# Token tiles in three groups instead of two, in a transformer layer with gathered experts

## The chip, the cores and the metric

One core of one Trainium2 chip. The metric is the device time of one launch in microseconds, the median of several runs.

## The reference

One layer over 512 tokens of width 1,024, in float32: two kinds of attention with a relative bias, an output product, then for every token 8 heads of 16 experts, each a row of 1,024 numbers gathered from `peer_u` and one from `peer_v`.

```python
def reference(x, w_in, w_out, ...):
    h = rms_norm(x, norm_mix_g)
    proj = h @ w_in
    o_diff = diff_attention(...)   # 4 heads, two causal softmax maps each
    o_nsa = nsa_attention(...)     # 8 heads: compressed, selected and window keys
    x = x + concat([o_diff, o_nsa]) @ w_out
    x = x + peer_ffn(rms_norm(x, norm_ffn_g), ...)
    return rms_norm(x, final_norm_g)

def peer_ffn(...):                 # 8 heads, top 16 of 128 x 128 keys
    q = (xc @ w_q).reshape(...)
    s = einsum('chpk,hpnk->chpn', q, sub_keys)
    ...                            # top 16 per half, then top 16 of the 256 sums
    h = gelu(einsum('cd,chkd->chk', xc, u[e]))
    return einsum('chk,chkd->cd', gate * h, v[e])
```

## The kernel before

The 512 tokens are four tiles of 128. A first stage projects all tiles; then come attention, output product and norm of group 0 (tiles 0 and 1), with nothing gathered. After that run 32 expert units, one for each tile and head: GpSimd issues 16 gathers of 128 rows (512 KB each) from `peer_u` and 16 from `peer_v` into rings of 8 buffers, VectorE takes the dot products with u, TensorE adds 12 of the 16 v rows by diagonal weights and VectorE the other 4. Units 0 to 15 belong to tiles 0 and 1, units 16 to 31 to tiles 2 and 3; two neighbouring units are the same head for two tiles, share its query weights, and are prepared two units ahead. The dense work of tiles 2 and 3 is cut into steps that are placed between the experts of units 0 to 13 (`PLACES`).

Of the kernel before, what the change touches and what calls it, by code (L numbers as in the profile page):

```python
# [23 lines left out]
ALU = mybir.AluOpType  # L24
# [3 lines left out]
P = 128  # L28
# [22 lines left out]
NG = 2  # L51
GT = NT // NG
GU = PH * GT
NU = NG * GU
# [45 lines left out]

def attention_units():


    units, m, ends = [], 0, []
    for g in range(NG):
        tiles = range(GT * g, GT * g + GT)
# [9 lines left out]
        heads = [(h, br) for h in range(NH) for br in (1, 2)]  # L116
        order = [(h, br, i) for i in tiles for h, br in heads] if g == 0 else [(h, br, i) for h, br in heads for i in tiles]
        for h, br, i in order:
            units.append(("att", i, br, h, m, 1))
            m += 1  # L120
        ends.append(len(units))
    return units, m, ends


def build_layer(nc, A, out):
    ctx = ExitStack()
    with ctx:
# [49 lines left out]
        bias0 = [at(80, 8, GT * P), at(36, N_BIAS - 8, GT * P)]  # L177
# [5 lines left out]
        sp0 = at(182, SP0, GT * P)  # L183
        wide = at(164, KD, 2 * P + 3 * NH)

        mixT = [at(116, KD, GT * P), at(80, KD, GT * P)]
        wo = [at(132, KD, D), at(36, KD, D)]
# [3 lines left out]
        hx = [at(164, GT, D), at(68, GT, D)]  # L191
        hxT = at(172, KD, GT * P)
# [53 lines left out]
        s_wo = [sem(f"s_wo{g}") for g in range(NG)]  # L246
        s_bias0 = sem("s_bias0")
# [59 lines left out]
        for q, (name, _) in enumerate(pieces):  # L307
            if name in ("vv", "dv0", "dv1"):
                jobs += [(name, q, c) for c in range(GT)]
                values += [(name, q, c) for c in range(GT, NT)]  # L310
            else:
                jobs += [(name, q, c) for c in range(2)]
# [7 lines left out]
        LATE_PARTS = (range(0, 2), range(2, 4), range(4, 6), (6,), (7,))  # L320
# [52 lines left out]

        def grp(n):
            return 0 if n < ends[0] else 1
# [24 lines left out]
        bias_heads = list(range(N_BIAS))  # L400

        def bias_units(hb):
            return [n for n in range(ends[0], ends[1]) if units[n][0] != "cmp"
                    and (units[n][3] if units[n][0] == "diff" else DH + units[n][3]) == hb]
# [4 lines left out]
        POST = [5, 8]  # L409
        SUBLN = 15  # L410

        RT_GROUP, RT_SUBLN, RT_FFN = 1 + GT, 2, 3
        RT_FINAL = 2 + NG * RT_GROUP
        SOFTMAX, COMBINE, TURN, TURNED, SUM, OUT = 0, 1, 2, 3, 4, 5
        LATE = [{SOFTMAX: 0, COMBINE: 1, TURN: 2, TURNED: 2, SUM: 3, OUT: 4},
                {SOFTMAX: 1, COMBINE: 2, TURN: 3, TURNED: 3, SUM: 4, OUT: 5}]

        def attention_steps(g):
            return ends[g] - (ends[g - 1] if g else 0) + LATE[g][OUT]
# [4 lines left out]
        def unit_at(g, s, stage):  # L424

            n = (ends[g - 1] if g else 0) + s - (LATE[g][stage] if stage is not None else 0)
            return n if (ends[g - 1] if g else 0) <= n < ends[g] else None


        T_MIX = (30, LATE[0][OUT] + GT * DH + 2 * GT + 2 * NH)  # L430
        T_GATES = len(LATE_PARTS) * GT + 1
        T_OUT = T_MIX[1] + 1
        OUT_PARTS = (range(0, 3), range(3, 6), range(6, KD))
        T_NORM = T_OUT + 2 * len(OUT_PARTS)
        T_HX = (T_NORM + 3, T_NORM + 4)
        T_HEAD = ends[0] + 1
        T_PREPARE = attention_steps(0) - 1
        TILE0_UNITS = T_MIX[1] - LATE[0][OUT]
        assert units[TILE0_UNITS - 1][1] == 0 and units[TILE0_UNITS][1] == 1 and T_HX[1] < T_HEAD < T_PREPARE
        assert T_MIX[0] >= len(LATE_PARTS) * len(values) and T_MIX[0] > SUBLN + GT * DH + GT * DH // 2  # L440
# [3 lines left out]
        SIX, FIVE, FOUR, THREE = (1, 3, 6, 9, 12, 14), (2, 5, 8, 11, 14), (3, 7, 11, 14), (4, 9, 14)  # L444
        PLACES = [(14,), (6, 12), FOUR, FIVE, FOUR, FIVE, FOUR, SIX, FIVE, SIX, FIVE, SIX, THREE, (9,)]
        places, left = {}, dense_steps(1)
        for n in range(GU - 2):
            for j in PLACES[n]:
                if left:
                    places[(n, j)] = dense_steps(1) - left  # L450
                    left -= 1
        assert not left
# [4 lines left out]
        def _(sy):  # L457
# [19 lines left out]
            for q, (name, parts) in enumerate(pieces):  # L477
# [14 lines left out]
                if q == 6:  # L492
                    sy.wait_ge(s_bcopy, 32)
                    load(bias0[0], skewed(0, 8, GT * P), s_bias0)
                    load(bias0[1], skewed(8, N_BIAS - 8, GT * P), s_bias0)
# [23 lines left out]
            def step_of(n):  # L519

                return n - ends[0] + LATE[1][SOFTMAX]

            where = {s: n * TOPK + j for (n, j), s in places.items()}
            events = []
            for hb in bias_heads:
                free = step_of(bias_units(hb - 2)[-1]) if hb >= 2 else None
                events.append((where[free] if hb >= 2 else -1, 0, hb))
            for k in range(1, NG * PH):
                events.append((2 * (k - 1) * TOPK - 2 * TOPK + KD, 1, k))
            last_step = step_of(ends[1] - 1)  # L530
            events.append((where[last_step + LATE[1][OUT] - LATE[1][SOFTMAX]], 2, 0))
            for key, kind, k in sorted(events):
                if key >= GU * TOPK - 2 * TOPK:
                    continue
                if kind == 0:
                    if k == 0:
                        sy.wait_ge(s_sm, M1)
                    if k >= 2:
                        m = units[bias_units(k - 2)[-1]]
                        sy.wait_ge(s_sm, m[4] + m[5])  # L540
                    load(bias1[:, k % 2:k % 2 + 1, :], skewed(k, 1, SEQ), s_bias1[k % 2])
                elif kind == 1:
                    sy.wait_ge(s_qT_ps, k)
                    load_head(k)
                else:
                    sy.wait_ge(s_mx, ends[1])
                    load(wo[1], wo_d, s_wo[1])
            rest = [k for key, kind, k in sorted(events) if kind == 1 and key >= GU * TOPK - 2 * TOPK]
            sy.wait_ge(s_mx, ends[1])
            load(g_fin, A["final_norm_g"].partition_broadcast(P), s_gfin)  # L550
            for k in rest:
                sy.wait_ge(s_qT_ps, k)
                load_head(k)
# [6 lines left out]
        def _(g):  # L560
# [43 lines left out]
            def unit(n, slot):  # L604
# [25 lines left out]
        def _(act):  # L630
# [24 lines left out]
            def gate_exponentials(g, j):  # L655

                wait_evacuated(act, j)
                wait_evacuated(act, j + 1)
                v = gates[:, GT * g:GT * (g + 1), :]
                act.activation(v, v, ACT.Exp, scale=-1.0).then_inc(s_gx, 1)  # L660

            for j in range(0, J_LATE, 2):
# [3 lines left out]
                if j == J_CMP + 2:  # L666
                    act.wait_ge(s_cmp_ps, 1)
                    copy(kcmpT[0:64, :], ps[4][0:64, 0:2 * N_CMP], 0.5)
                    copy(kcmpT[64:128, :], ps[4][64:128, 0:2 * N_CMP], 0.5)
                    copy(vcmp[0:N_CMP, :, :], ps[5][0:N_CMP, 0:2 * HD].rearrange("p (a d) -> p a d", a=2),  # L670
                         0.5).then_inc(s_cmp, 1)

                    gate_exponentials(0, J_VV)
                    act.wait_ge(s_lx, 1)
                    act.activation(stat[:, 10:12], stat[:, 8:10], ACT.Exp).then_inc(s_le, 1)
                act.wait_ge(s_pj, j + 1)
                evacuate(copy, s_evA, j)

# [23 lines left out]
            def first_head(a):  # L702

                if a == 0:
                    act.wait_ge(s_skT_ps, 1)
                    copy(sk_T, ps[3][:, 256:512].rearrange("p (a n) -> p a n", a=2), 1.0).then_inc(s_skT, 1)
                act.wait_ge(s_qT_ps if a else s_q0_ps, 1)
                copy(qT[:, :, a * P:(a + 1) * P], ps[2].rearrange("p (a n) -> p a n", a=2)[:, :, a * P:(a + 1) * P],
                     1.0).then_inc(s_qT if a else s_q0, 1)

            def head(k):
# [4 lines left out]
                copy(qT, ps[2].rearrange("p (a n) -> p a n", a=2), 1.0).then_inc(s_qT, 1)  # L716
# [12 lines left out]
            def mix_columns(a, c, bank):  # L729

                act.wait_ge(s_mixT_ps, 2 * a + c + 1)
                act.activation(mixT[0][:, 4 * c:4 * c + 4, a * P:(a + 1) * P], bank.rearrange("p (a n) -> p a n", a=4),
                               ACT.Copy, scale=cols[:, 40:41] if c == 0 else 1.0).then_inc(s_mixT, 1)

            def square_tile(g, a):

                act.wait_ge(s_x2, 2 * GT * g + 2 * a + 2)
                square_sum(x[:, GT * g + a, :], D, 16 + a)
                root(stat[:, 24 + a:25 + a], ss[:, 16 + a:17 + a], D)

            def hx_columns(g, a, c, bank):

                act.wait_ge(s_hxT_ps, 2 * GT * g + 2 * a + c + 1)
# [837 lines left out]
```

## Time and profile before

| | |
|---|---|
| time, median of 3 (us) | 1878.65 (1860.24 to 1880.36) |
| the profiled execution's own time / span of its trace (us) | one of 1880.36, 1860.24, 1878.65 / 1887.9 |
| VectorE / TensorE / GpSimd busy | 1293.8 / 1396.2 / 1146.3 us |
| `peer_u` and `peer_v` gathers | 512 and 512, 6.5 us each from issue to landing |
| loads of `peer_w_q` (a head's query weights) | 16, 1,024 KB each, 11.1 us to landing; 128 KB of sub-keys with each |
| loads of `w_out` | 2, 4,096 KB each, 20.3 us |
| loads of the bias | 12 of 256 KB for tiles 2 and 3, 6.3 us |
| first gather issued | 317.8 us |

The span runs from the first to the last record of the trace. DMA share is the mean busy share of the 16 DMA engines. A busy share is an average; what ends a wait is read from the stage in question.

### The profile page before, as it was taken

How to read it: one execution, taken by the hardware profiler on the slowest of the kernel's cores; microseconds unless marked ns; L12 is line 12 of the kernel's file. 1: busy time of each engine (PE TensorE's matmuls, PEld its weight loads, DVE VectorE, ACT ScalarE, POOL GpSimd, SP SyncE). 2: the span in 40 equal slices, each digit the busy share in tenths (PEclk: the TensorE clock that was granted, in tenths of full speed). 3: DMA queues.
4: the chain of work that ended last, by engine and by line, in shares of the span. 5: the costliest groups of instructions: out<-in, count | busy, mean ns of one | idle time of the engine just before them, and what ended most of it. 6: DMA issues, size and time to landing. Idle time of an engine off the chain costs nothing. (4 is left out here: it accounts for less than half of the span.)

```text
span 1887.9 us, 17151 instructions
## 1 busy us (share of the span) xinstructions
PE 1396.2 (74%) x4009; PEld 727.1 (39%) x4009; DVE 1293.8 (69%) x3250; ACT 323.1 (17%) x964; POOL 1146.3 (61%) x1036
## 2 busy tenths in 40 slices
PE   7999997557797979796967575757566657675566
PEld 3466755423454535453433232323232323232222
DVE  1103435798898898984787878687877776777763
ACT  3002323112212322221121010101010101010002
POOL 0000002657677777675577777777777777777773
PEclk9999678778888889797988887878787888788888
DMA  7723002989989999999799999999999999999997
GB/s 254 190 64 137 1 1 74 384 304 367 338 308 402 370 408 349 380 345 409 277 366 371 394 369 381 358 372 369 387 361 371 350 371 351 370 371 357 360 377 259
DMA packets 202347, 595.98 MB, mean 316 GB/s; under 512 B 28464, under 2 KB 66009, under 8 KB 202118
## 3 DMA queue, kind: packets, MB, share of 16 engines
q0 software_dynamic: 147456, 536.94, 75.5%
q1 hardware_dynamic: 54790, 57.98, 9.5%
q8 instruction: 29, 0.48, 0.1%
q14 instruction: 72, 0.59, 0.1%
HBM read 592.19 MB, written 6.06 MB: 317 GB/s over the span
## 5 line engine op out<-in xcount | busy, mean ns | idle before, releaser
L1153 PE MATMUL bank<-arena 128*128 128x512 f32 x1536 | 818.9, 680 | 346.9 <-DMA arena<-in_peer_v,eidx 140.0
L578 POOL DMA_INDIRECT arena<-in_peer_u,eidx x512 | 576.0, 1125 | 538.6 <-DVE eidx L1373 315.5
L1453 DVE CUSTOM_DVE_ANT_0 arena<-arena 128x1024 f32<-128x1024 f32 x512 | 608.7, 1223 | 171.0 <-DMA arena<-in_peer_u,eidx 163.7
L578 POOL DMA_INDIRECT arena<-in_peer_v,eidx x512 | 568.8, 1111 | 185.0 <-issue 142.9
L1153 PEld LDWEIGHTS bank<-arena 128*128 128x128 f32 x1536 | 319.0, 217 | 781.2 <-issue 654.0
L632 ACT ACTIVATE arena<-bank 128x256 f32<-128x256 f32 (+6 forms) x183 | 79.9, 444 | 729.5 <-PE bank L952 189.1
L1459 DVE SCALAR_TENSOR_TENSOR arena<-arena,wgt 128x1024 f32<-128x1024 f32 x128 | 165.1, 1290 | 17.9 <-DMA arena<-in_peer_v,eidx 16.9
L1054 PE MATMUL bank<-arena 128*128 128x256 f32 x480 | 124.3, 401 | 0.0
L817 ACT ACTIVATE arena<-arena,wgt 128x128 f32<-128x128 f32 x384 | 115.7, 387 | 21.1 <-DVE wgt L1479 19.9
L1054 PEld LDWEIGHTS bank<-arena 128*128 128x128 f32 x480 | 97.3, 206 | 42.1 <-issue 31.1
L882 PE MATMUL bank<-arena 128*128 128x512 f32 x256 | 110.4, 593 | 1.1 <-ACT arena L654 1.1
L972 PE MATMUL bank<-arena 128*128 128x64 f32 (+1 forms) x400 | 67.2, 308 | 58.9 <-DVE arena L1323 37.3
L1278 DVE CUSTOM_DVE_ANT_0 arena<-bank,arena 128x384 f32<-128x384 f32 (+3 forms) x96 | 46.8, 487 | 65.7 <-PE bank L934 54.1
L972 PEld LDWEIGHTS bank<-arena 128*128 128x128 f32 x400 | 64.3, 233 | 62.4 <-issue 57.6
L726 ACT ACTIVATE eg<-cv,ncv 128x16 f32<-128x16 f32 x32 | 9.8, 306 | 402.4 <-DVE ncv L1362 402.4
L882 PEld LDWEIGHTS bank<-arena 128*128 128x128 f32 x256 | 48.5, 190 | 61.6 <-issue 60.3
L995 PE MATMUL bank<-arena 128*128 128x512 f32 x128 | 59.8, 618 | 10.6 <-DMA arena<-in_w_out 9.8
L688 ACT ACTIVATE arena<-arena,nmax 128x384 f32<-128x384 f32 (+3 forms) x96 | 53.4, 556 | 70.7 <-DVE nmax L1280 70.5
L934 PE MATMUL bank<-arena 64*128 64x128 f32 (+3 forms) x128 | 64.1, 590 | 0.0
L880 PE MATMUL bank<-arena 128*128 128x256 f32 (+1 forms) x192 | 61.2, 462 | 0.0
L1197 DVE COPY arena<-bank 128x128 f32<-128x128 f32 (+4 forms) x15 | 6.3, 442 | 76.5 <-PE bank L882 54.9
L811 ACT ACTIVATE th<-gel 128x16 f32<-128x16 f32 x32 | 6.9, 215 | 261.7 <-DVE gel L1471 261.7
(148 smaller groups left out, 1017.6 us busy)
## 6 DMA issues: line engine op xcount, KB each, us to landing
arena<-in_peer_w_q SPq DMA_DIRECT2D x16, 1024.0 KB, 11.1
arena<-in_w_out SPq DMA_DIRECT2D x2, 4096.0 KB, 20.3
arena<-in_peer_u,eidx POOLq DMA_INDIRECT x512, 6.5
arena<-in_peer_v,eidx POOLq DMA_INDIRECT x512, 6.5
arena<-in_w_in SPq DMA_DIRECT2D x7, 1024.0 KB, 5.4
bias_copies<-bias_rows SPq DMA_DIRECT2D x1, 3840.0 KB
arena<-bias_copies SPq DMA_DIRECT2D x12, 256.0 KB, 6.3
arena<-in_x SPq DMA_DIRECT2D x4, 512.0 KB, 5.3
```

The costliest lines, as they stand in the source:

```text
L578: g.indirect_dma_start(ring[:, j % RING, :], None, table, bass.IndirectOffsetOnAxis(eidx[:, slot, j:j + 1], 0)).then_inc(sems[j % RING], 16)
L632: return act.activation(o, i, ACT.Copy, scale=scale)
L817: act.activation(diag[:, pe_rows(j), :], ident, ACT.Copy, scale=wgt[:, slot % 2, j:j + 1]).then_inc(s_dg, 1)
L880: ins = mm(b[:, 0:n], hT[:, k, c * P:(c + 1) * P], w[:, k, 0:n], start=st, stop=en)
L882: ins = mm(b[:, :], w[:, k, c * P:(c + 1) * P], hT[:, k, :], start=st, stop=en)
L934: ins = mm(b[:, 0:P * (i + 1)], nqT[r, c, i * P:(i + 1) * P], keys[r, 0:P * (i + 1)], start=True, stop=True)
L972: ins = mm(o, pt[:, n % 2, kt * P:(kt + 1) * P], v, start=kt == 0, stop=kt == i)
L995: ins = mm(bank[:, :], mixT[g][:, k, a * P:(a + 1) * P], wo[g][:, k, c * 512:(c + 1) * 512], start=k == 0, stop=k == KD - 1)
L1054: ins = mm(ps[2][:, c * GT * P:(c + 1) * GT * P], wq[:, i, c * P:(c + 1) * P], hxT[:, i, :], start=i == 0, stop=i == KD - 1)
L1153: ins = mm(ps[c][:, :], diag[:, pe_rows(j), :], v_ring[:, j % RING, c * 512:(c + 1) * 512], start=j == 0, stop=j == TOPK - 2)
L1453: v.tensor_tensor_reduce(r, r, hx[t // GT][:, t % GT, :], 1.0, 0.0, ALU.mult, ALU.add, hdot[:, slot % 2, j:j + 1]).then_inc(s_dot, 1)
L1459: v.scalar_tensor_tensor(x[:, t, :], v_ring[:, j % RING, :], wgt[:, slot % 2, j:j + 1], x[:, t, :], ALU.mult, ALU.add).then_inc(s_vdv, 1)
```

## The change

Tiles form three groups, {0}, {1} and {2, 3}. Only tile 0's attention is done ahead of the units. Tile 1's dense work is placed in units 0 to 5, that of tiles 2 and 3 in units 6 to 13. Units 0 to 7 are the heads of tile 0, 8 to 15 those of tile 1, 16 to 31 alternate between tiles 2 and 3. So a head's weights are loaded and its query product is done for each of tiles 0 and 1 (128 columns), and once for tiles 2 and 3 (256). `w_out` is loaded again for tile 1, in eight chunks through three buffers, and the bias again for its heads.

```diff
-NG = 2
-GT = NT // NG
-GU = PH * GT
-NU = NG * GU
+GROUPS = ((0,), (1,), (2, 3))
+NG = len(GROUPS)
+GT = 2
+GROUP_OF = [g for g, tiles in enumerate(GROUPS) for _ in tiles]
+FIRST_UNIT = [PH * tiles[0] for tiles in GROUPS]
+FIRST_HEAD = [PH * g for g in range(NG)]
+NU = PH * NT
+GU = FIRST_UNIT[NG - 1]
...
+def tile_of(n):
+    return n // PH if n < GU else GROUPS[NG - 1][n % 2]
+
+def head_of(n):
+    return n if n < GU else FIRST_HEAD[NG - 1] + (n - GU) // 2
...
-        LATE_PARTS = (range(0, 2), range(2, 4), range(4, 6), (6,), (7,))
+        LATE_PARTS = (range(0, 4), range(4, KD))
...
+        SIX, SEVEN, EIGHT = (1, 4, 6, 9, 11, 14), (1, 3, 6, 8, 10, 12, 14), (0, 2, 4, 6, 8, 10, 12, 14)
+        PLACES = {1: [SIX, SEVEN, SEVEN, SEVEN, SEVEN, SEVEN],
+                  2: [SEVEN, SEVEN, SEVEN, SEVEN, EIGHT, EIGHT, SEVEN, SEVEN]}
+        places = {}
+        for g in range(1, NG):
+            slots = [(n, j) for n, js in enumerate(PLACES[g], FIRST_UNIT[g] - 2 - (len(PLACES[g]))) for j in js]
...
+            def load_bias(b):
+                g, hb = bias_loads[b]
+                w = bias_width(g)
+                load(bias1[:, b % 2:b % 2 + 1, SEQ - w:SEQ], skewed(hb, 1, w), s_bias1[b % 2])
+
+            def load_chunk(k):
+                load(wo_chunk[k % 3], wo_d[:, k, :], s_chunk[k % 3])
...
                 for j in range(TOPK):
                     if first and j == 4:
-                        g.wait_ge(s_wo_ps, 2 * GT)
+                        g.wait_ge(s_wo_ps, 2)
                         turn()
...
+            def chunk_product(k):
+
+                pe.wait_ge(s_chunk[k % 3], 16 * (k // 3 + 1))
+                for c in range(2):
+                    ins = mm(ps[6 + c][:, :], mixT[1][:, k, :], wo_chunk[k % 3][:, c * 512:(c + 1) * 512],
+                             start=k == 0, stop=k == KD - 1)
...
-                if prep and slot % 2 == 0:
+                start_head = prep and (g < NG - 1 or slot % 2 == 0)
...
+                if start_head:
                     head_start(k, n + 2)
                 for j in range(TOPK):
-                    if prep and slot % 2 == 0:
+                    if start_head:
                         for part in HEAD_PARTS.get(j, ()):
-                            head_part(part)
+                            head_part(part, g)
...
+            def early_head(k):
+
+                head_start(k, k if k else None)
+                for part in range(KD):
+                    head_part(part, 0)
+                scores(k, k, k, P)
```

## Rows read from the trace of the kernel before

**Rows 1.** Timeline of TensorE: start us, us, engine, line, operation; first output products.

```profile
261.55 1.17 PE L995 MATMUL bank<-arena 128*128 128x512 f32 x1
...
307.93 1.55 PE L995 MATMUL bank<-arena 128*128 128x512 f32 x3 [0.83 <-ACT arena L732]
```

**Rows 2.** Busy time by stretch: start, dense units, and units without dense work.

```profile
core 0: us, PE busy (x) PEld busy (x) DVE busy (x) ACT busy (x) POOL busy (x), PEclk, DMA share, GB/s
300.00:320.00 20.00, 18.23 (x76) 11.04 (x75) 9.69 (x37) 2.16 (x5) 1.93 (x2) 0.98 0.03 5
320.00:340.00 20.00, 11.01 (x49) 8.87 (x47) 10.70 (x24) 6.37 (x11) 15.56 (x15) 0.71 0.94 333
560.00:640.00 80.00, 66.81 (x215) 37.24 (x213) 72.72 (x182) 19.27 (x67) 62.03 (x57) 0.87 1.00 386
1250.00:1500.00 250.00, 165.80 (x377) 78.11 (x376) 188.68 (x419) 26.04 (x89) 194.38 (x170) 0.81 0.98 365
```

**Rows 3.** Page, part 3: DMA queues with packets, MB and share of 16 engines.

```profile
q0 software_dynamic: 147456, 536.94, 75.5%
q1 hardware_dynamic: 54790, 57.98, 9.5%
```

More of the change, by code:

```diff
@@ L98, in pe_rows @@
     return j - j // 4
+def tile_of(n):
+    return n // PH if n < GU else GROUPS[NG - 1][n % 2]
+def head_of(n):
+    return n if n < GU else FIRST_HEAD[NG - 1] + (n - GU) // 2
 def attention_units():
     units, m, ends = [], 0, []
-    for g in range(NG):
-        tiles = range(GT * g, GT * g + GT)
+    for tiles in GROUPS:
         for h in range(DH):
@@ L114, in attention_units @@
                 m += 1
[L116 to L120, printed above, removed]
+        for h in range(NH):
+            for br in (1, 2):
+                for i in tiles:
+                    units.append(("att", i, br, h, m, 1))
+                    m += 1
         ends.append(len(units))
@@ L246, in build_layer @@
         s_wo = [sem(f"s_wo{g}") for g in range(NG)]
+        s_chunk = [sem(f"s_chunk{b}") for b in range(3)]
+        s_chunk_mm = sem("s_chunk_mm")
         s_bias0 = sem("s_bias0")
@@ L308, in build_layer @@
             if name in ("vv", "dv0", "dv1"):
-                jobs += [(name, q, c) for c in range(GT)]
-                values += [(name, q, c) for c in range(GT, NT)]
+                jobs += [(name, q, c) for c in GROUPS[0]]
+                values += [(name, q, c) for c in range(len(GROUPS[0]), NT)]
             else:
@@ L372, in build_layer, with first_of @@
         M1 = units[ends[0]][4]
+        def first_of(g):
+            return ends[g - 1] if g else 0
         def grp(n):
@@ L397, in head_rows, with bias_width, bias_units @@
             return slice(64 * half, 64 * half + 64), h % GROUP
-        bias_heads = list(range(N_BIAS))
-        def bias_units(hb):
-            return [n for n in range(ends[0], ends[1]) if units[n][0] != "cmp"
+        bias_loads = [(g, hb) for g in range(1, NG) for hb in range(N_BIAS)]
+        def bias_width(g):
+            return P * (GROUPS[g][-1] + 1)
+        def bias_units(g, hb):
+            return [n for n in range(ends[g - 1], ends[g]) if units[n][0] != "cmp"
                     and (units[n][3] if units[n][0] == "diff" else DH + units[n][3]) == hb]
[L409 to L413, printed above, removed]
+        POST = [9, 13, 9]
         SOFTMAX, COMBINE, TURN, TURNED, SUM, OUT = 0, 1, 2, 3, 4, 5
-        LATE = [{SOFTMAX: 0, COMBINE: 1, TURN: 2, TURNED: 2, SUM: 3, OUT: 4},
-                {SOFTMAX: 1, COMBINE: 2, TURN: 3, TURNED: 3, SUM: 4, OUT: 5}]
+        LATE = [{SOFTMAX: 0, COMBINE: 1, TURN: 2, TURNED: 2, SUM: 3, OUT: 4}] + \
+               [{SOFTMAX: 1, COMBINE: 2, TURN: 3, TURNED: 3, SUM: 4, OUT: 5}] * (NG - 1)
+        SUBLN = [len(tiles) * DH + LATE[g][OUT] + 2 for g, tiles in enumerate(GROUPS)]
+        RT_SUBLN, RT_FFN, roots = [], [], 1
+        for tiles in GROUPS:
+            RT_SUBLN.append(roots + 1)
+            roots += 1
+            for _ in tiles:
+                RT_FFN.append(roots + 1)
+                roots += 1
+        RT_FINAL = roots + 1
         def attention_steps(g):
-            return ends[g] - (ends[g - 1] if g else 0) + LATE[g][OUT]
+            return ends[g] - first_of(g) + LATE[g][OUT]
         def dense_steps(g):
@@ L424, in unit_at @@
         def unit_at(g, s, stage):
[L426 to L452, printed above, removed]
+            n = first_of(g) + s - (LATE[g][stage] if stage is not None else 0)
+            return n if first_of(g) <= n < ends[g] else None
+        T_GATES = len(LATE_PARTS) * (NT - 1) + 1
+        assert len(LATE_PARTS) * len(values) <= attention_steps(0)
+        SIX, SEVEN, EIGHT = (1, 4, 6, 9, 11, 14), (1, 3, 6, 8, 10, 12, 14), (0, 2, 4, 6, 8, 10, 12, 14)
[4 more added lines that the diff above has]
+            slots = [(n, j) for n, js in enumerate(PLACES[g], FIRST_UNIT[g] - 2 - (len(PLACES[g]))) for j in js]
+            assert len(slots) >= dense_steps(g), (g, len(slots), dense_steps(g))
+            for step_no, at_place in enumerate(slots[:dense_steps(g)]):
+                places[at_place] = (g, step_no)
+        where = {gs: n * TOPK + j for (n, j), gs in places.items()}
         block = ctx.enter_context(nc.Block())
@@ new lines, in load_chunk @@
+            def load_chunk(k):
+                load(wo_chunk[k % 3], wo_d[:, k, :], s_chunk[k % 3])
+            BIAS, HEAD, CHUNK, OUTPUT = range(4)
+            events = [(-1, BIAS, 0), (-1, BIAS, 1)]
+            for b in range(2, len(bias_loads)):
+                if bias_loads[b][0] > bias_loads[b - 2][0]:
+                    free = where[(1, attention_steps(1) + 10)]
+                else:
+                    g, hb = bias_loads[b - 2]
+                    free = where[(g, bias_units(g, hb)[-1] - first_of(g) + LATE[g][SOFTMAX])]
+                events.append((free, BIAS, b))
@@ L538, in _ @@
+            for k in range(1, NG * PH):
+                unit_of_head = k if k < GU else GU + 2 * (k - GU)
+                events.append((max((unit_of_head - 3) * TOPK + J_SCORES, -1), HEAD, k))
+            for k in range(KD):
+                events.append((where[(1, attention_steps(1) + max(k - 2, 0))], CHUNK, k))
+            events.append((where[(2, attention_steps(2) - 1)], OUTPUT, 0))
+            for key, kind, k in sorted(events):
+                if kind == BIAS:
                     if k >= 2:
-                        m = units[bias_units(k - 2)[-1]]
+                        m = units[bias_units(*bias_loads[k - 2])[-1]]
@@ L548, in _ @@
[L548 to L553, printed above, removed]
+                elif kind == CHUNK:
+                    if k == 0:
+                        sy.wait_ge(s_mx, ends[1])
+                    if k >= 3:
+                        sy.wait_ge(s_chunk_mm, k - 2)
+                    load_chunk(k)
+                else:
+                    sy.wait_ge(s_mx, ends[2])
+                    load(wo[2], wo_d, s_wo[2])
+                    load(g_fin, A["final_norm_g"].partition_broadcast(P), s_gfin)
@@ L654, in _, with gate_exponentials @@
                 act.activation(hT[:, k, :], ps[k % 4][:, :], ACT.Copy, scale=cols[:, k:k + 1]).then_inc(s_ht, 1)
[L655 to L659, printed above, removed]
+            def gate_exponentials(first, last, j):
+                for t in range(first, last):
+                    wait_evacuated(act, j + t - first)
+                v = gates[:, first:last, :]
                 act.activation(v, v, ACT.Exp, scale=-1.0).then_inc(s_gx, 1)
@@ L700, in turned_maps, with head @@
                     copy(pt[:, n % 2, 0:P * (i + 1)], b[:, 0:P * (i + 1)], 1.0).then_inc(s_pt, 1)
[L702 to L711, printed above, removed]
+            def head(k, w):
                 act.wait_ge(s_skT_ps, k + 1)
@@ L769, in step @@
                         evacuate(copy, s_evA, j)
-                    if 0 <= s - SUBLN < GT * DH:
-                        act.wait_ge(s_mx, (ends[g - 1] if g else 0) + GT * DH)
-                        a, h = divmod(s - SUBLN, DH)
-                        square_sum(mix[:, a, h * P:h * P + P], P, 8 + a * DH + h)
-                        if s - SUBLN == GT * DH - 1:
-                            root(stat[:, 16:24], ss[:, 8:16], P)
-                    if g == 0:
-                        beside(s)
+                    if 0 <= s - SUBLN[g] < gt * DH:
+                        act.wait_ge(s_mx, first_of(g) + gt * DH)
+                        a, h = divmod(s - SUBLN[g], DH)
+                        square_sum(mix[:, GROUPS[g][a] % 2, h * P:h * P + P], P, 8 + a * DH + h)
+                        if s - SUBLN[g] == gt * DH - 1:
+                            root(stat[:, 16:16 + gt * DH], ss[:, 8:8 + gt * DH], P)
@@ L779, in step @@
+                    if g == 0 and s == T_GATES:
+                        gate_exponentials(1, NT, J_LATE)
                     return
                 s -= attention_steps(g)
+                if s < gt:
+                    for c in range(2):
+                        mix_columns(g, s, c)
                 if g == 0:
-                    if s == 0:
+                    if s == 3:
+                        square_tile(0)
+                    elif s == 5:
                         for c in range(2):
-                            mix_columns(1, c, ps[4 + c])
-                    elif s == 3:
-                        square_tile(g, 1)
-                    elif s == 4:
-                        for c in range(2):
-                            hx_columns(g, 1, c, ps[4 + c])
-                        first_head(1)
-                        scores(1)
-                elif s == 0:
-                    for k in range(0, KD, 2):
-                        act.wait_ge(s_mixT_ps, g * KD // 2 + k // 2 + 1)
-                        act.activation(mixT[g][:, k:k + 2, :], ps[4 + k // 2 % 2].rearrange("p (a n) -> p a n", a=2),
-                                       ACT.Copy, scale=cols[:, 40:41] if k < DH else 1.0).then_inc(s_mixT, 1)
-                elif s in (3, 5):
-                    square_tile(g, int(s == 5))
-                elif s == 7:
-                    for a in range(GT):
@@ new lines, in step @@
+                            hx_columns(0, 0, c)
+                elif g == 1:
+                    if s == 9:
+                        square_tile(1)
+                    elif s == 11:
+                        for c in range(2):
+                            hx_columns(1, 0, c)
+                else:
+                    if s in (4, 6):
+                        square_tile(GROUPS[g][s // 2 - 2])
+                    elif s in (6, 8):
+                        pass
+                    if s in (7, 8):
@@ L818, in weights, with unit @@
                                        scale=wgt[:, slot % 2, j:j + 1]).then_inc(s_dg, 1)
-            def unit(n, slot, k, dense, prep):
+            def unit(n, slot, k, w, dense, prep):
                 for j in range(TOPK):
                     if prep and j == J_SCORES:
-                        if slot % 2 == 0:
-                            head(k)
+                        if w == P or slot % 2 == 0:
+                            head(k, w)
                         scores(n + 2)
                     if dense and (n, j) in places:
-                        step(1, places[(n, j)])
+                        step(*places[(n, j)])
                     if dense and (n, j) == PREPARE_2:
@@ L833, in unit @@
                 weights(n, slot)
+            head(0, P)
+            scores(0)
             gate_exps(0, 0)
+            head(1, P)
+            scores(1)
             gate_exps(1, 1)
             for n in range(GU):
-                unit(n, n % 4, n // 2 + 1, True, True)
+                unit(n, n % 4, head_of(n + 2), P if n + 2 < GU else GT * P, True, True)
             with act.Fori(GU // 4, NU // 4 - 1) as quad:
                 for s in range(4):
-                    unit(quad * 4 + s, s, quad * 2 + (s // 2 + 1), False, True)
+                    unit(quad * 4 + s, s, quad * 2 + (s // 2 + head_of(GU + 2) - GU // 2), GT * P, False, True)
             for n in range(NU - 4, NU):
-                unit(n, n % 4, n // 2 + 1, False, n < NU - 2)
+                unit(n, n % 4, head_of(n + 2) if n < NU - 2 else None, GT * P, False, n < NU - 2)
             for t in range(NT):
-                act.wait_ge(s_acc, GU * (t // GT) + GU - GT + t % GT + 1)
+                act.wait_ge(s_acc, max(n for n in range(NU) if tile_of(n) == t) + 1)
                 square_sum(x[:, t, :], D, 28 + t)
@@ L973, in sums @@
                 ins.then_inc(s_pv, 1)
-            def turn_mix(g):
-                for k in range(0, KD, 2):
-                    c = k // 2
-                    if c >= 2:
-                        pe.wait_ge(s_mixT, g * KD // 2 + c - 1)
-                    for b in range(2):
-                        for a in range(GT):
-                            ins = transpose(ps[4 + c % 2][:, (b * GT + a) * P:(b * GT + a + 1) * P],
-                                            mix[:, a, (k + b) * P:(k + b + 1) * P], ident)
-                    ins.then_inc(s_mixT_ps, 1)
@@ L1000, in turn_hx_half, with out_product @@
-            def turn_hx_half(g, a, c, bank):
+            def out_product(g, a, c):
+                for k in range(KD):
+                    ins = mm(ps[6 + c][:, :], mixT[g][:, k, a * P:(a + 1) * P], wo[g][:, k, c * 512:(c + 1) * 512],
+                             start=k == 0, stop=k == KD - 1)
+                ins.then_inc(s_wo_ps, 1)
+            def chunk_product(k):
+                pe.wait_ge(s_chunk[k % 3], 16 * (k // 3 + 1))
+                for c in range(2):
+                    ins = mm(ps[6 + c][:, :], mixT[1][:, k, :], wo_chunk[k % 3][:, c * 512:(c + 1) * 512],
+                             start=k == 0, stop=k == KD - 1)
+                    if k == KD - 1:
+                        ins.then_inc(s_wo_ps, 1)
+                if k < KD - 3:
+                    ins.then_inc(s_chunk_mm, 1)
@@ L1057, in head_part, with scores @@
                     ins.then_inc(s_qT_ps, 1)
-            def scores(n, slot, k):
-                if slot % 2 == 0:
+            def scores(n, slot, k, w):
+                if w == P or slot % 2 == 0:
                     pe.wait_ge(s_skT, k + 1)
-                    if isinstance(n, int) and n == 0:
-                        pe.wait_ge(s_q0, 1)
-                    else:
-                        pe.wait_ge(s_qT, k + 1)
-                else:
-                    if isinstance(n, int) and n == 1:
-                        pe.wait_ge(s_qT, 1)
+                    pe.wait_ge(s_qT, k + 1)
+                else:
                     pe.wait_ge(s_sc, n)
+                a = 0 if w == P else slot % 2
                 for c in range(2):
-                    ins = mm(ps[3][:, c * P:(c + 1) * P], qT[:, c, slot % 2 * P:(slot % 2 + 1) * P], sk_T[:, c, :],
+                    ins = mm(ps[3][:, c * P:(c + 1) * P], qT[:, c, a * P:(a + 1) * P], sk_T[:, c, :],
                              start=True, stop=True)
                 ins.then_inc(s_sc_ps, 1)
-            def first_head(a):
-                pe.wait_ge(s_hxT, 2 * a + 2)
-                if a == 0:
-                    head_start(0, None)
-                for c in range(2):
-                    for i in range(KD):
-                        ins = mm(ps[2][:, (c * GT + a) * P:(c * GT + a + 1) * P], wq[:, i, c * P:(c + 1) * P],
-                                 hxT[:, i, a * P:(a + 1) * P], start=i == 0, stop=i == KD - 1)
-                ins.then_inc(s_qT_ps if a else s_q0_ps, 1)
-                scores(a, a, 0)
+            def early_head(k):
[3 more added lines that the diff above has]
+                scores(k, k, k, P)
             def step(g, s):
+                gt = len(GROUPS[g])
                 if s < attention_steps(g):
@@ L1094, in step @@
                         sums(n)
-                    if g == 1 and (n := unit_at(g, s, None)) is not None:
+                    if g > 0 and (n := unit_at(g, s, None)) is not None:
+                        if g == 2 and n == ends[1]:
+                            pe.wait_ge(s_hxT, 2 * GROUPS[1][0] + 2)
                         products(n)
@@ L1100, in step @@
                 s -= attention_steps(g)
-                if g == 0:
-                    if s == 0:
-                        pe.wait_ge(s_mx, ends[0])
+                if s < gt:
+                    if s == 0:
+                        pe.wait_ge(s_mx, ends[g])
+                    pe.wait_ge(s_nrm, GROUPS[g][s] + 1)
+                    for c in range(2):
+                        if s:
+                            pe.wait_ge(s_mixT, 2 * GROUPS[g][0] + c + 1)
+                        turn_mix_half(g, s, c)
@@ L1104, in step @@
+                if g == 0:
+                    if s in (1, 2):
+                        if s == 1:
+                            pe.wait_ge(s_mixT, 2)
+                            pe.wait_ge(s_wo[0], 16)
+                        out_product(0, 0, s - 1)
+                    elif s == 5:
+                        pe.wait_ge(s_hx, 1)
                         for c in range(2):
-                            turn_mix_half(1, c, ps[4 + c])
-                    elif s in (1, 2):
+                            turn_hx_half(0, 0, c)
+                elif g == 1:
+                    if 1 <= s < 1 + KD:
@@ L1107, in step @@
                         if s == 1:
[L1108 to L1131 removed]
+                            pe.wait_ge(s_mixT, 2 * GROUPS[1][0] + 2)
@@ new lines, in step @@
+                        chunk_product(s - 1)
+                    elif s == 11:
+                        pe.wait_ge(s_hx, GROUPS[1][0] + 1)
+                        for c in range(2):
+                            turn_hx_half(1, 0, c)
+                else:
+                    if 2 <= s < 6:
+                        a, c = divmod(s - 2, 2)
+                        t = GROUPS[g][a]
+                        if s == 2:
+                            pe.wait_ge(s_mixT, 2 * GROUPS[g][-1] + 2)
+                            pe.wait_ge(s_wo[g], 16)
+                        if a == 1:
+                            pe.wait_ge(s_x2, 2 * GROUPS[g][0] + c + 1)
+                        out_product(g, a, c)
+                    elif s in (7, 8):
+                        a = s - 7
+                        pe.wait_ge(s_hx, GROUPS[g][a] + 1)
@@ L1260, in softmax_in @@
                 hb = h if kind == "diff" else DH + h
-                if kind != "cmp" and n >= ends[0] and n == bias_units(hb)[0]:
-                    dve.wait_ge(s_bias1[hb % 2], 16 * (hb // 2 + 1))
+                g = GROUP_OF[i]
+                if kind != "cmp" and g > 0:
+                    lb = bias_loads.index((g, hb))
+                    if n == bias_units(g, hb)[0]:
+                        dve.wait_ge(s_bias1[lb % 2], 16 * (lb // 2 + 1))
                 for m in range(m0, m0 + nm):
@@ L1426, in step @@
                             ins.then_inc(s_nrm, 1)
-                    if g == 0:
-                        beside(s)
+                    if g == 0 and s == T_GATES:
+                        output_gates(1)
                     return
@@ L1432, in step, with hx_of @@
                     if s in (1, 2):
-                        add_out(0, 1, s - 1, ps[5 + s])
-                    elif s == 3:
-                        norm_tile(0, 1)
-                    return
-                if s in (3, 6):
-                    norm_tile(g, int(s == 6))
-                if 1 <= s < 5:
-                    a, c = divmod(s - 1, 2)
-                    add_out(g, a, c, ps[6 + c])
+                        add_out(0, s - 1)
+                    elif s == 4:
+                        norm_tile(0, 0)
+                elif g == 1:
+                    if s == 9:
+                        add_out(1, 0)
+                        add_out(1, 1)
+                    elif s == 10:
+                        norm_tile(1, 0)
+                else:
+                    if 3 <= s < 7:
+                        add_out(GROUPS[g][(s - 3) // 2], (s - 3) % 2)
+                    if s in (5, 7):
+                        norm_tile(g, (s - 5) // 2)
             for s in range(dense_steps(0)):
                 step(0, s)
-            dve.wait_ge(s_hx, GT)
+            prepare(0, 0)
+            dve.wait_ge(s_hx, 1)
             weigh = Steps(dve, s_wc)
+            def hx_of(t):
+                return hx[GROUP_OF[t]][:, t - GROUPS[GROUP_OF[t]][0], :]
             def dot(n, slot, t, j):
@@ L1452, in dot @@
                 r = u_ring[:, j % RING, :]
-                v.tensor_tensor_reduce(r, r, hx[t // GT][:, t % GT, :], 1.0, 0.0, ALU.mult, ALU.add,
+                v.tensor_tensor_reduce(r, r, hx_of(t), 1.0, 0.0, ALU.mult, ALU.add,
                                        hdot[:, slot % 2, j:j + 1]).then_inc(s_dot, 1)
@@ L1488, in add_sum, with unit @@
                 dve.wait_ge(s_accl, n + 1)
-            def unit(n, slot, g, before, dense, prep):
-                t = GT * g + slot % 2
-                t1, t2 = tile_before(n, slot, g, 1), tile_before(n, slot, g, 2)
+            def unit(n, slot, before, dense, prep):
+                t, t1, t2 = (tile_back(n, slot, back) for back in range(3))
                 if before == 2:
```

248 lines of the change are left out of this document (84 added, 164 removed).

## The prediction

> Once the expert units run, the kernel is bound by its DMA engines: in a stretch without dense work and in one with it they are busy for a share of 0.98 to 1.00 of the time, while VectorE is at 75% and 91% [rows 2]. Ahead of the first gather the bound is another: a chain of dense work with TensorE nearly full and the DMA engines idle [rows 2].
>
> The change takes tile 1's attention off that first chain. Tile 0's output product begins at 261.5 us and tile 1's at 307.9 [rows 1], and gathers are in full flow from about 320 [rows 2]. Without tile 1's score maps in between, I put tile 0's product at about 245. But tile 0's tail, hidden so far beside tile 1's attention, now stands alone: product, norm, turns, a whole query head, scores, top-16, an estimated 45 us. So gathers start near 290, some 30 us sooner.
>
> Against that it adds traffic while the DMA engines are full. Heads are no longer shared by tiles 0 and 1: 24 loads of 1,152 KB instead of 16. w_out is read once more (4,096 KB) and the bias of tile 1 is twelve loads of 128 KB. That is some 15.2 MB, of which about 1.2 MB lands before the gathers. Queue q1 takes 9.5% of the span for 58 MB, 3.1 us a MB, the gathers 75.5% for 537 MB, 2.65 us a MB [rows 3]; 14 MB cost 37 to 43 us. The sum is -30 + 40 = +10 us. The rest of tiles 2 and 3's dense work is packed into 8 units in place of 14, which brings VectorE near 93% but leaves DMA the limit [rows 2]; I add 2 us.
>
> The other side: if the short first group starts the gathers 55 us sooner and the denser units close the remaining DMA gaps, it ends faster, near 1,855 us.
>
> I predict 1,890 us, range 1,856 to 1,922; faster by over 1%: 0.20, within 1%: 0.43, slower by over 1%: 0.37.

## The result and the profile after

| | before | after |
|---|---|---|
| time, median of 20 runs each (us) | 1871.65 (1860.24 to 1887.75) | 1883.14 (1875.58 to 1893.81) |
| ratio, 95% interval | | 1.0062 [1.0043, 1.0082] |
| span of the profiled execution (us) | 1887.9 | 1888.8 |
| first gather issued (us) | 317.8 | 266.1 |
| HBM read | 592.2 MB | 606.6 MB |

The changed kernel is slower by 11.5 us, 0.6%. The two profiled executions differ by 0.9 us only, since the one of before (1887.9) is longer than all of its 20 timed runs; they show where time moved, and the medians show by how much the kernels differ. Every ratio here compares fast runs alone, so it need not be the quotient of the two medians beside it.

The timeline of TensorE after, where [rows 1] had 261.55 and 307.93 (columns as there):

```profile
222.08 16.36 PE L996 MATMUL bank<-arena 128*128 128x512 f32 x32 [0.69 <-ACT arena L750]
243.53 1.97 PE L1014 MATMUL bank<-arena 128*128 128x128 f32 x8 [5.09 <-DVE arena L1387]
...
246.67 5.69 PE L1041 MATMUL bank<-arena 128*128 128x128 f32 x32
```

Tile 0's output product begins at 222.08; norm, turns (L1014: transposes of the normed rows) and the first query heads (L1041) follow one after the other, and the first gather stands at 266.1.

Busy time by stretch, after, which answers to [rows 2]:

```profile
core 0: us, PE busy (x) PEld busy (x) DVE busy (x) ACT busy (x) POOL busy (x), PEclk, DMA share, GB/s
260.00:280.00 20.00, 11.60 (x64) 10.45 (x64) 12.19 (x33) 1.43 (x5) 11.16 (x10) 0.76 0.71 245
280.00:300.00 20.00, 7.14 (x24) 4.78 (x22) 17.07 (x62) 4.72 (x17) 16.04 (x14) 0.50 0.97 364
600.00:640.00 40.00, 23.05 (x85) 12.99 (x84) 30.18 (x90) 10.49 (x30) 17.62 (x18) 0.79 0.79 289
...
1250.00:1500.00 250.00, 159.60 (x354) 74.37 (x353) 190.72 (x435) 29.30 (x100) 195.96 (x173) 0.80 0.99 378
```

The gathers run 52 us sooner, but between 600 and 640 us the DMA engines are at 0.79. The queues of the page, part 3, after, against [rows 3]:

```profile
q0 software_dynamic: 147456, 536.94, 75.2%
q1 hardware_dynamic: 68150, 72.40, 11.7%
```

The added loads are 14.4 MB and some 42 us of 16 engines' time (11.7% of 1888.8 less 9.5% of 1887.9). The prediction put that on the time as a cost.

GpSimd's record shows the exchange best. First before, then after: what ended the idle time of GpSimd ahead of its gathers, in us and times. "issue" is the 0.30 us between two gathers when nothing is waited for; "eidx" is the wait for the first unit; "hdot" is a dot product that has yet to free a u buffer, "PE bank" a sum over v.

```profile
  DVE eidx L1373: 315.5, 1
  issue: 280.6, 918
  DVE hdot L1453: 71.9, 20
  PE bank L1153: 50.8, 84
  DVE arena L1459: 4.7, 1
```

```profile
  issue: 275.6, 899
  DVE eidx L1370: 263.8, 1
  DVE hdot L1450: 126.8, 29
  PE bank L1143: 63.9, 94
  DVE arena L1456: 4.7, 1
```

With the gathers' own busy time from part 5 of each page (576.0 + 568.8 us before, 564.0 + 570.6 after), GpSimd's time adds up:

| us | before | after |
|---|---|---|
| idle until the first gather | 315.5 | 263.8 |
| gather instructions | 1144.8 | 1134.6 |
| issue gaps | 280.6 | 275.6 |
| waits for dot products and sums | 127.4 | 195.4 |

52 us are gained at the start and 68 are lost in waits inside the stream, while instructions and gaps shrink by 15. The stretches between the first `peer_u` gathers of units 0, 6 and 16 and the last gather of all, taken from the start times of the gathers, show which of these belong to the change:

| us | before | after |
|---|---|---|
| first gather (unit 0) | 317.8 | 266.1 |
| units 0 to 5 | 283.4 | 284.4 |
| units 6 to 15 | 488.8 | 555.9 |
| units 16 to 31, to the last gather | 779.7 | 764.3 |

The 15.4 us that come back in the last row cannot be put down to the change: both kernels do the same work there, and in the traces of the six experiments, none of which changes that work but by extra loads or smaller gathers, the row reads 759.5 to 782.6. It is this row that makes the two spans equal. At the first gather of unit 16 the changed kernel is 16.4 us behind (1106.4 against 1090.0).

Where the 68 us of waits lie shows when the waits of GpSimd are asked for the stretch 600 to 1,100 us; before, then after:

```profile
POOL arena L578 <- issue: 88.2, 288, 0.7
POOL arena L578 <- DVE hdot L1453: 35.2, 10, 12.8
POOL arena L578 <- PE bank L1153: 23.8, 31, 4.5
```

```profile
POOL arena L606 <- DVE hdot L1450: 97.5, 20, 13.9
POOL arena L606 <- issue: 72.0, 235, 0.5
POOL arena L606 <- PE bank L1143: 30.2, 29, 4.4
```

127.7 against 59.0 us, 68.7 more: all of the added waits are in the stretch where the dense work of tiles 2 and 3 now stands in 8 units. One such wait, in the timeline of GpSimd and then of TensorE, after:

```profile
611.26 0.94 POOL L606 DMA_INDIRECT arena<-in_peer_v,eidx  x1 [0.31 <-issue]
623.49 1.14 POOL L606 DMA_INDIRECT arena<-in_peer_u,eidx  x1 [11.29 <-DVE hdot L1450]
```

```profile
605.77 0.49 PE L963 MATMUL bank<-arena 128*128 128x128 f32 x3
619.18 2.05 PE L983 MATMUL bank<-arena 128*128 128x128 f32 x8 [12.92 <-DVE arena L1310]
```

VectorE is in the preparation of a unit (its top-16 and indices) from 607.6 to 618.7 us and then in a dense step. The result (L1310) that TensorE waits for comes at 618.7, as the first operation of that step, and the next dot product at 621.5, behind it. GpSimd issues nothing for 11 us.

### The profile page after: what moved, and what is told of

Its sections match the earlier page's. It is cut to its first block and busy times, and to the rows that moved or that the text cites. A ratio compares the mean times of both kernels' runs of the same rounds, so it can differ in the third digit from the quotient of the medians.

```text
span 1888.8 us, 17718 instructions
## 1 busy us (share of the span) xinstructions
PE 1388.5 (74%) x4249; PEld 735.8 (39%) x4249; DVE 1293.9 (69%) x3251; ACT 328.0 (17%) x980; POOL 1136.0 (60%) x1036
## 3 DMA queue, kind: packets, MB, share of 16 engines
q1 hardware_dynamic: 68150, 72.40, 11.7%
## 5 line engine op out<-in xcount | busy, mean ns | idle before, releaser
L606 POOL DMA_INDIRECT arena<-in_peer_u,eidx x512 | 564.0, 1101 | 509.5 <-DVE eidx L1370 263.8
L606 POOL DMA_INDIRECT arena<-in_peer_v,eidx x512 | 570.6, 1114 | 225.3 <-issue 136.2
L1143 PEld LDWEIGHTS bank<-arena 128*128 128x128 f32 x1536 | 316.3, 218 | 737.8 <-issue 651.8
L660 ACT ACTIVATE arena<-bank 128x256 f32<-128x256 f32 (+6 forms) x198 | 83.8, 431 | 719.1 <-PE bank L963 198.9
L1041 PEld LDWEIGHTS bank<-arena 128*128 128x128 f32 x768 | 130.4, 218 | 54.8 <-issue 48.6
L1041 PE MATMUL bank<-arena 128*128 128x128 f32 (+1 forms) x768 | 150.3, 342 | 0.0
L983 PE MATMUL bank<-arena 128*128 128x64 f32 (+1 forms) x400 | 62.9, 294 | 88.3 <-DVE arena L1320 60.9
L983 PEld LDWEIGHTS bank<-arena 128*128 128x128 f32 x400 | 58.2, 215 | 92.7 <-issue 89.3
L893 PEld LDWEIGHTS bank<-arena 128*128 128x128 f32 x256 | 48.5, 190 | 61.4 <-issue 60.3
L945 PE MATMUL bank<-arena 64*128 64x128 f32 (+3 forms) x128 | 56.9, 527 | 0.0
L1191 DVE COPY arena<-bank 128x256 f32<-128x256 f32 (+4 forms) x15 | 6.3, 442 | 66.6 <-PE bank L893 55.2
L891 PE MATMUL bank<-arena 128*128 128x256 f32 (+1 forms) x192 | 47.1, 392 | 0.0
```

The source lines that it names most:

```text
L606: g.indirect_dma_start(ring[:, j % RING, :], None, table, bass.IndirectOffsetOnAxis(eidx[:, slot, j:j + 1], 0)).then_inc(sems[j % RING], 16)
L660: return act.activation(o, i, ACT.Copy, scale=scale)
L891: ins = mm(b[:, 0:n], hT[:, k, c * P:(c + 1) * P], w[:, k, 0:n], start=st, stop=en)
L893: ins = mm(b[:, :], w[:, k, c * P:(c + 1) * P], hT[:, k, :], start=st, stop=en)
L945: ins = mm(b[:, 0:P * (i + 1)], nqT[r, c, i * P:(i + 1) * P], keys[r, 0:P * (i + 1)], start=True, stop=True)
L983: ins = mm(o, pt[:, n % 2, kt * P:(kt + 1) * P], v, start=kt == 0, stop=kt == i)
```

## Experiments

**Fewer bytes in the added loads.** The first theory was the prediction's: time is lost by the traffic. The rival: it is lost by waits that the packing makes. This run is the changed kernel with 9.6 of the 14.4 added MB left out.

```diff
-                load(wq, wq_d[:, :, bass.ts(k % PH, 256)], s_wq)
+                if PH <= k < 2 * PH:
+                    load(wq[:, 0:1, :], wq_d[:, 0:1, bass.ts(k % PH, 256)], s_wq)
+                else:
+                    load(wq, wq_d[:, :, bass.ts(k % PH, 256)], s_wq)
...
-                load(wo_chunk[k % 3], wo_d[:, k, :], s_chunk[k % 3])
+                n = D if k < 3 else P
+                load(wo_chunk[k % 3][:, 0:n], wo_d[:, k, 0:n], s_chunk[k % 3])
```

> The changed kernel with every instruction and wait kept, but with fewer bytes in the loads that the change added: for heads 8 to 15 (tile 1) only one eighth of the query weights is loaded, and of w_out's chunks 3 to 7 only 128 of 1,024 columns, 9.6 MB less in all; so tile 1's later heads and output product use stale weights. Theory A (the added traffic is paid at the price of queue q1, 3.1 us a MB, since the DMA engines are the limit): some 30 us less than the changed kernel's 1883, so 1853, ratio to before about 0.990. Theory B (the loss is idle DMA time, from dense steps packed more tightly, and the added loads fill gaps): 8 us less or fewer, 1875 or more, ratio 1.002 or more.

Measured: 1878.10 us against 1877.78 before, ratio 1.0021 [0.9986, 1.0056]. From the 1.0062 of the whole change that is 0.4%, some 8 us, and the intervals overlap; the lower end of this one, 0.9986, would make it 14. The 30 us of theory A did not come.

**Only the packing, in the kernel before.**

```diff
-        SIX, FIVE, FOUR, THREE = (1, 3, 6, 9, 12, 14), (2, 5, 8, 11, 14), (3, 7, 11, 14), (4, 9, 14)
-        PLACES = [(14,), (6, 12), FOUR, FIVE, FOUR, FIVE, FOUR, SIX, FIVE, SIX, FIVE, SIX, THREE, (9,)]
+        SEVEN, EIGHT = (1, 3, 6, 8, 10, 12, 14), (0, 2, 4, 6, 8, 10, 12, 14)
+        PLACES = [()] * 6 + [SEVEN, SEVEN, SEVEN, SEVEN, EIGHT, EIGHT, SEVEN, SEVEN]
```

> The kernel before (two groups, gathers start at 318 us), with one thing changed: the dense steps of tiles 2 and 3 stand in units 6 to 13, at the places that the changed kernel gives them, instead of units 0 to 13. No byte is added. Theory A (only the traffic costs): within 4 us of before, ratio 0.998 to 1.002. Theory B (packing leaves DMA engines idle, since gathers wait for dot products behind dense steps): 10 to 20 us more than before, ratio 1.005 to 1.011.

Measured: 1935.13 us against 1877.78, ratio 1.0351 [1.0247, 1.0455]. That is 57 us by the medians, and 46 to 85 by the interval, where theory B allowed 20 at most; its four runs lie between 1927.75 and 1944.11, above all 19 of before (1889.33 at most). Not a byte was added. The waits of GpSimd in 600 to 1,100 us:

```profile
POOL arena L578 <- DVE hdot L1453: 120.9, 27, 28.1
POOL arena L578 <- issue: 64.0, 208, 0.5
POOL arena L578 <- PE bank L1153: 34.9, 35, 4.5
```

155.8 us of waits, where before had 59.0. Over the whole span:

```profile
  DVE hdot L1453: 135.8, 32
  PE bank L1153: 59.3, 84
```

That is 195.1 instead of 127.4 us, as much as in the changed kernel. Units 0 to 5, free of dense work here, took 261.1 us instead of 283.4, and units 6 to 15 took 571.2 instead of 488.8. The 57 us are the net of the two.

**Only more traffic, in the kernel before.**

```diff
-            for k in rest:
...
+            for i, k in enumerate(rest):
                 sy.wait_ge(s_qT_ps, k)
                 load_head(k)
+                if i:
+                    sy.wait_ge(s_more, 16 * i)
+                else:
+                    sy.wait_ge(s_wo_ps, 2 * NT)
+                load(at(80, KD, 256), wq_d[:, :, bass.ts(k % PH, 256)], s_more)
+            sy.wait_ge(s_more, 16 * len(rest))
```

> The kernel before, with seven further loads of 1,024 KB (query weights of a head, into a free buffer that nothing reads) in units 15 to 28, where no dense work stands: 7.3 MB more. Theory A: paid in full, 7.3 times 3.1 us, some 22 us more, ratio about 1.012. Theory B: taken up by gaps in the DMA engines' time, less than 8 us more, ratio under 1.004.

Measured: 1871.26 us against 1877.78, ratio 0.9960 [0.9902, 1.0018]. 7.3 MB more cost nothing that can be measured, in the very stretch where the DMA share reads 0.98; even the upper end, 1.0018, is 3 us where theory A wanted 22. Theory A falls for the units without dense work. The loads that the change adds stand in earlier units, and for those only the run with fewer bytes speaks.

**Dense step ahead of the preparation, on VectorE.** This asks whether the picture at 608 us, a preparation in front of a dense step, makes most of the loss.

```diff
+                    if dense and (n, j) in places:
+                        step(*places[(n, j)])
                     if prep and j == J_PREPARE and not (isinstance(n, int) and n == 0):
                         prepare(n + 2, (slot + 2) % 4)
-                    if dense and (n, j) in places:
-                        step(*places[(n, j)])
```

> The changed kernel; on VectorE, where a dense step and the preparation of a unit (top-16, some 11 us) stand at the same expert (place 12, in 13 of the 14 dense units; in the kernel before in 4), the dense step now comes ahead of the preparation instead of behind it, as it already does on ScalarE. Theory C (the preparation holds the dense step's results back, TensorE waits for them with its v sums behind, and so do the gathers): over 15 us less than the changed kernel's 1883, so under 1868, ratio to before below 0.998. Theory D (it is the number of dense steps between two dot products that delays them, whatever their order): within 5 us of the changed kernel, ratio 1.004 to 1.009.

Measured: 1870.44 us against 1870.75, ratio 1.0020 [0.9982, 1.0059]. The gain over the change's 1.0062 is 0.4%, short of the 15 us of theory C and a little more than theory D's 5, so the value lies in neither range, and the intervals overlap. GpSimd's idle time by what ended it:

```profile
  DVE hdot L1450: 146.0, 36
  PE bank L1143: 33.8, 69
  DVE arena L1456: 3.6, 1
```

The waits for v sums halve, from 63.9 to 33.8 us, but those for dot products grow from 126.8 to 146.0: 183.4 us in all instead of 195.4.

**The same swap in the packed kernel before.** The edit is the same two lines, in the kernel with the packed `PLACES`.

> The kernel before with the steps of tiles 2 and 3 packed into units 6 to 13 (1935 us, 3.5% over before), and the same swap of order on VectorE. Theory C: at least 20 us of the packing's 57 come back, ratio 1.024 or less. Theory D: within 6 us of the packed kernel, ratio 1.032 to 1.038.

Measured: 1928.31 us against 1870.75, ratio 1.0310 [1.0229, 1.0390]. Theory C wanted 1.024 or less; 4 parts in a thousand came back of 35, and the intervals overlap here too. Both values lie a little below the range of theory D (1.004 and 1.032 at least), which their intervals reach. So order is a small part of the packing's price, if it is one; what the larger part is, these two runs do not show.

**Half the bytes in every gather.** What, then, bounds the stream?

```diff
-                g.indirect_dma_start(ring[:, j % RING, :], None, table,
+                h = 512 * (j // RING)
+                g.indirect_dma_start(ring[:, j % RING, h:h + 512], None, table.rearrange("e (c d) -> (e c) d", c=2),
```

> The kernel before, with as many gathers and instructions, but each gather brings half a row (512 of 1,024 numbers, 2 KB) into one half of its buffer, so half the gathered bytes; the other half of the buffer holds older numbers, and VectorE and TensorE work on the whole buffer as before. Theory E (gathers are bound by the bytes that the DMA engines move, as the prediction had it): the 15 units between 1,100 and 1,800 us take VectorE's 34.5 us or a little more each instead of 46.7, and the time falls by over 250 us, to under 1,620. Theory F (the gathers are bound by the instructions on GpSimd that issue them, 1.11 us and 0.30 us between two, 45 us for the 32 of a unit): the time stays within 60 us of before, over 1,810.

Measured: 1879.35 us in one run, against 1872.08 for a run of before on the same chip. Theory E falls, by over 250 us. Busy time by stretch of this kernel, then of the kernel before:

```profile
core 0: us, PE busy (x) PEld busy (x) DVE busy (x) ACT busy (x) POOL busy (x), PEclk, DMA share, GB/s
...
1100.00:1800.00 700.00, 446.51 (x996) 202.40 (x995) 520.56 (x1162) 74.23 (x250) 554.97 (x477) 0.83 0.65 189
```

```profile
1100.00:1800.00 700.00, 452.18 (x994) 206.38 (x995) 522.47 (x1167) 74.52 (x251) 550.85 (x475) 0.81 0.98 366
```

At about half the bytes a second, 477 gathers are issued in 700 us where 475 were, and the DMA engines are at 0.65.

## Why the prediction was right on the time and wrong on its reasons

The prediction said 1,890 us, 10 to 12 more than before, and 1883.14 was measured against 1871.65. Its sum was "gathers start 30 us sooner, 14 MB of added traffic cost 40 us, packing costs 2", set on the 1878.65 us that three runs of before had given. The way the start and the packing would move the time was right, and so was the chain of work ahead of the first gather; the sizes were not. The start brought 52, packing done alone cost 57, and the bytes cost something between nothing and 8 us that the runs do not tell from nothing. That the errors cancelled was luck.

**Main cause.** An expert unit is the gathers and sums of one tile and head. The changed kernel is slower because the dense work of tiles 2 and 3 (attention, output product, norm) is packed into 8 expert units instead of 14, which costs more than the early start brings. Done alone in the kernel before, with nothing else changed, the packing made the time 1935.13 us against 1877.78, 57 us (ratio 1.0351 [1.0247, 1.0455]). In the traces of the two kernels the gathers start 51.7 us sooner (266.1 instead of 317.8), the lead is still 50.7 us at the first gather of unit 6, and at that of unit 16 it has become a lag of 16.4 us: units 6 to 15 took 555.9 us instead of 488.8. GpSimd, which issues the gathers, waited 68 us more for dot products and v sums (195.4 instead of 127.4 us), all of it between 600 and 1,100 us, where tiles 2 and 3 now stand.

The 57 us are not the price of packing within the changed kernel. Alone, packing also frees units 0 to 5 of dense work, which took 261.1 us instead of 283.4, while units 6 to 15 took 571.2; in the changed kernel tile 1's work fills units 0 to 5 again (284.4 us). Why units 6 to 15 cost less there was not tested, and no run took the 8 added query products or tile 1's dense work out of it.

**"Once the units run, the kernel is bound by its DMA engines": the step that failed.** It was read from a DMA share of 0.98 to 1.00. With half the bytes in every gather the kernel still took 1879.35 us, beside 1872.08 of before, at a DMA share of 0.65. What is full, in the units without dense work, is GpSimd: in 1,250 to 1,500 us before its 170 gather instructions are busy 194.38 us, and with 0.30 us between two of them, 51 us, that makes 245 of 250. The busy time alone is 78%, because the profile counts the gap between two instructions as idle "issue". The rows were there: 1.11 us for a gather and 0.30 for the gap, 32 times, is 45 us, and at 475 gathers in 700 us a unit of 32 took 47.2.

**"14 MB cost 37 to 43 us": wrong, it follows from that step.** The MB were right (14.4 more on queue q1), and so was their time on the DMA engines (some 42 us), but that was time on engines that did not set the pace. Seven more loads of 1,024 KB in the kernel before, in units without dense work, gave a ratio of 0.9960 [0.9902, 1.0018]. With 9.6 MB taken out of the added loads the changed kernel came to 1.0021 [0.9986, 1.0056] instead of 1.0062, some 8 us less, and the two intervals overlap.

**"Gathers start some 30 us sooner": right in kind, too small.** The tail of tile 0 was estimated well: 45 us, and it took 44 from output product to first gather. The product itself was put at 245 us and began at 222. TensorE's clock differed as well as its work. Busy time by stretch, before and then after:

```profile
core 0: us, PE busy (x) PEld busy (x) DVE busy (x) ACT busy (x) POOL busy (x), PEclk, DMA share, GB/s
200.00:240.00 40.00, 40.00 (x130) 26.96 (x129) 15.30 (x91) 15.63 (x63) 0.00 (x0) 0.57 0.00 1
```

```profile
200.00:240.00 40.00, 36.76 (x130) 22.44 (x128) 12.82 (x69) 12.82 (x38) 0.00 (x0) 0.87 0.00 1
```

Before, TensorE was busy without a break and its granted clock was 0.57, most of the stretch at 1.2 GHz; after, it was busy for 36.76 of 40 us and had 0.87, mostly 2.4 GHz. What of the 23 us is clock and what is work taken out was not separated.

**"Packing brings VectorE near 93% but leaves DMA the limit; I add 2 us": the term that was mis-sized most.** The stretch of 600 to 1,100 us, before and then after:

```profile
600.00:1100.00 500.00, 383.83 (x1157) 201.73 (x1155) 401.92 (x1015) 98.00 (x277) 353.17 (x329) 0.88 0.97 369
600.00:1100.00 500.00, 395.79 (x1414) 220.77 (x1413) 385.69 (x1013) 114.94 (x326) 300.65 (x284) 0.87 0.90 332
```

After, VectorE was busy 385.69 us, 77%, less than before (401.92), as fewer gathers went through (284 instead of 329), and the packing alone still cost 57 us. The busy share was the wrong yardstick. GpSimd can only run 8 `peer_u` gathers ahead of the dot products, since their ring has 8 buffers, so a stretch in which VectorE is in a preparation and in dense steps stops it: at 612 us it issued nothing for 11.29 us, until the dot product behind a preparation and a dense step was done, and a stream without slack does not make that up. Putting the dense step ahead of the preparation in VectorE's order gained about 0.4% in both kernels that had the packing (1.0020 for the changed kernel instead of 1.0062; 1.0310 instead of 1.0351 for the kernel before with its dense work packed), with overlapping intervals, so the order at that one place is a small part at most. How the rest divides between VectorE's own dense work and its round trips with TensorE and ScalarE was not settled. Tile 1's dense work in units 0 to 5 cost what that of tiles 2 and 3 had cost there: the six units took 284.4 us after and 283.4 before, and 261.1 with no dense work in them.

**"The other side", a faster kernel near 1,855 us: half of it came.** It wanted a start 55 us sooner and DMA gaps closed by the denser units. The start came (52); the gaps opened instead of closing, as the DMA share of 0.90 in 600 to 1,100 us, 0.97 before, shows.

## What to carry to other kernels

A DMA share near 1 does not prove that bytes are the limit: halve the bytes, or add some, before a sum is built on it. For a stream of gathers, add the gap between two instructions to their busy time and compare that with the length of a unit (here 45 us of 47). Where such a stream is full, an early start is worth nearly its whole length (51.7 us at the first gather, 50.7 at unit 6), but work beside it should be spread thinly, since a stretch in which its consumers are away for longer than the ring lasts is lost, whatever their mean busy share. And where two traces have the same span, compare them at the same unit of work, in a part that the change leaves alone too: here that part differed by 15.4 us by itself.

## What the runs showed of the hardware

- The share of the 16 DMA engines and the bandwidth are not the same: at 366 GB/s it read 0.98, and at 189 GB/s, with 2 KB instead of 4 KB a row and as many gathers, 0.65 (1,100 to 1,800 us). The median time to landing of a `peer_u` gather fell from 6.5 to 3.7 us.
- A gather instruction on GpSimd takes 0.94 us (median) and up to 1.99. In the kernel before, 189 of the 1,024 took over 1.3 us, and 186 of them overlapped one of VectorE's dot products over 1,024 numbers (1.22 us, both inputs in SBUF), where 423 of the 835 shorter ones (51%) did; in the changed kernel it was 183 of 184. The 393 gathers that began while a dot product was running took 1.36 us on average, the other 631 took 0.97. The Trainium skill, "SBUF — State Buffer", section "SBUF: two separate sides", says that a VectorE operation with two SBUF inputs and a GpSimd operation that reads SBUF take one pair of ports as an exclusive lock: whichever starts first holds it, and the other waits. The trace agrees in which operation stretches a gather; that the lock is the reason was not tested here.
- The same section warns that DMA engines can look blocked when it is GpSimd that cannot write descriptors, while VectorE runs an operation in a 2-port mode. The run with half the bytes agrees only in that the issuing side set the pace: the time did not fall (1879.35 us, before 1872.08), with the DMA engines at 0.65. Whether a lock of ports has a part in that pace was not tested.
